# A four-tap convolution and one weight rounding moved to other items of an attention loop

## What was changed

The rounding of the fourth out-projection tile stands in ScalarE's `meanwhile` after item 5 (the sixth), not after item 1. The convolution's twelve pieces stand in VectorE's `meanwhile` after items 0 to 11, not after items 16 to 27; the semaphore `conv_ready` is raised after item 11, not after item 27. The instructions themselves are the same.

```diff
@@ ScalarE, attention: meanwhile(i) @@
-                    if i == 1:
+                    if i == 5:
                         round_tile(BASE[f"rec_in{l}"] + REC_TILES - 1 + 4)
@@ VectorE, attention: meanwhile(i) @@
-                    if 16 <= i < 28:
-
-                        tap, pair = (i - 16) // 3, (i - 16) % 3
+                    if i < 12:
+
+                        tap, pair = i // 3, i % 3
                         for c in range(2 * pair, 2 * pair + 2):
                             w = param(f"conv{l}", 6 * tap + c)
                             if tap == 0:
                                 ins = V.tensor_scalar(conv[:, c, :], cv[:, c, 0:T], w, None, ALU.mult)
                             else:
                                 ins = V.scalar_tensor_tensor(conv[:, c, :], cv[:, c, tap:tap + T], w, conv[:, c, :], ALU.mult, ALU.add)
-                        if i == 27:
+                        if i == 11:
                             ins.then_inc(S["conv_ready"], 1)
                         elif pair == 2:
                             link(ins)
```

## The computation

```python
def causal_dwconv(x, w):
    C = x.shape[-1]
    return lax.conv_general_dilated(x, w[:, None, :], window_strides=(1,), padding=[(w.shape[0] - 1, 0)],
                                    dimension_numbers=('NWC', 'WIO', 'NWC'), feature_group_count=C)

def gated_deltanet(pc, conv_w, a_log, dt_bias, o_norm):
    q, k, v, z, b_in, a_in = split_cols(pc.astype(jnp.float32), GDN_SPLITS)
    qkv = jax.nn.silu(causal_dwconv(jnp.concatenate([q, k, v], axis=-1), conv_w.astype(jnp.float32)))
    ...

def first_block(...):
    for l in range(DEPTH):
        x = x + 0.5 * swiglu(...)
        p = rms_norm(x, mix_norm[l]) @ w_in[l]
        pa, pb, pc = split_cols(p, GROUP_SPLITS)
        ya = dsa_attention(pa, att_q_norm[l], att_k_norm[l])
        ...
        yc = gated_deltanet(pc, gdn_conv[l], gdn_a_log[l], gdn_dt_bias[l], gdn_o_norm[l])
        x = x + jnp.concatenate([ya, yb, yc], axis=-1) @ w_out[l]
        ...
```

## Baseline

| what | value |
|---|---|
| time, median of 3 runs (lowest to highest) | 3452.07 us (3449.22 to 3455.37) |
| profiled execution, its own time | 3448.69 us |
| profiled execution, its span | 3446.9 us |
| PE busy | 3339.2 us (97%) |
| VectorE (DVE) busy | 1401.6 us (41%) |
| ScalarE (ACT) busy | 1263.0 us (37%) |
| GpSimd (POOL) busy | 1664.9 us (48%) |
| attention items of the first layer | about 553 to 612 us from the span's start |
| attention items of the second layer | about 1701 to 1765 us |

### Profiler output for the unedited kernel

The page is one execution under the profiler, slowest core; times in us unless marked ns, Lnnn a source line. Parts: engine busy times, 40 slices in busy tenths (PEclk is TensorE's granted clock), DMA queues, the critical chain, the costliest instruction groups (busy, mean ns, idle before and its releaser), DMA issues.

```text
span 3446.9 us, 47178 instructions
## 1 busy us (share of the span) xinstructions
PE 3339.2 (97%) x16868; PEld 2744.2 (80%) x16868; DVE 1401.6 (41%) x2731; ACT 1263.0 (37%) x1984; POOL 1664.9 (48%) x2046
## 2 busy tenths in 40 slices
PE   8999998899999999999979999999999999999999
PEld 7888776788888888887658888878767888878887
DVE  5431598855221422138787522214563110241100
ACT  4222436534222422234563422223533332343321
POOL 5765543005665566655400366654304555445554
PEclk9999999799999999999989999999999999999999
DMA  5443321103443344323210244432202222222222
GB/s 188 146 146 110 110 88 60 38 13 130 144 146 116 123 145 142 127 90 112 74 50 1 80 152 146 134 110 75 80 1 80 94 95 97 86 81 97 97 98 98
DMA packets 114416, 344.72 MB, mean 100 GB/s; under 512 B 13368, under 2 KB 28376, under 8 KB 114160
## 3 DMA queue, kind: packets, MB, share of 16 engines
q1 hardware_dynamic: 98016, 287.30, 25.3%
q10 hardware_dynamic: 16272, 55.65, 4.8%
HBM read 334.99 MB, written 6.85 MB: 99 GB/s over the span
## 4 chain that ended last, share of the span: by engine, by line
PE 89%; DVE 7%; ACT 2%; issue 1%; DMA 1%; SPq 0%; DVEq 0%; ACTq 0%
PE ps L2450 25%; PE ps L2452 24%; PE ps L2451 24%; PE ps L2473 1%; PE ps L2474 1%; PE ps L2478 1%; PE ps L2603 1%; PE ps L3237 1%; DVE mem L2041 1%; DVE mem L2042 1%; DVE core_mem L1883 1%; DVE mem L2040 1%; PE ps L2533 1%; PE ps L2537 1%; PE ps L2534 1%
## 5 line engine op out<-in xcount | busy, mean ns | idle before, releaser
L793 POOL TENSOR_TENSOR w_lo<-w_raw,w_hi 128x256 fp32r<-128x256 f32 x2032 | 1658.7, 848 | 1751.1 <-ACT w_hi L843 1744.3
L2450 PE MATMUL ps<-h_hi,w_hi 128*128 128x512 f32 x2608 | 1020.0, 391 | 0.9 <-ACT mem L1060 0.9
L2452 PE MATMUL ps<-h_hi,w_lo 128*128 128x512 f32 x2608 | 1015.9, 390 | 0.0
L2451 PE MATMUL ps<-h_lo,w_hi 128*128 128x512 f32 x2608 | 1015.7, 389 | 0.0
L843 ACT ACTIVATE w_hi<-w_raw 128x1024 fp32r<-128x1024 f32 x508 | 536.6, 1058 | 917.6 <-DMA w_raw<-in_tiles 903.6
L2450 PEld LDWEIGHTS ps<-h_hi,w_hi 128*128 128x128 f32 x2608 | 489.9, 188 | 113.2 <-issue 6.1
L2452 PEld LDWEIGHTS ps<-h_hi,w_lo 128*128 128x128 f32 x2608 | 489.9, 188 | 102.7
L2451 PEld LDWEIGHTS ps<-h_lo,w_hi 128*128 128x128 f32 x2608 | 489.9, 188 | 100.5
L2451 PE MATMUL ps<-a_lo,w_hi 128*128 (+1 forms) x1120 | 435.8, 389 | 0.0
L2452 PE MATMUL ps<-a_hi,w_lo 128*128 (+1 forms) x1056 | 410.9, 389 | 0.0
L2450 PE MATMUL ps<-a_hi,w_hi 128*128 (+1 forms) x1056 | 410.8, 389 | 0.0
(11 more groups left out here) (497 smaller groups left out, 3510.7 us busy)
## 6 DMA issues: line engine op xcount, KB each, us to landing
w_raw<-in_tiles SPq DMA_DIRECT2D x500, 512.0 KB, 3.3
ada_raw<-in_ada_tiles ACTq DMA_DIRECT2D x96, 512.0 KB, 3.3
mem<-mem SPq DMA_DIRECT2D x80, 64.0 KB, 2.1
w_raw<-turned_tiles SPq DMA_DIRECT2D x8, 512.0 KB, 3.9
x<-in_x_t SPq DMA_DIRECT2D x2, 1024.0 KB, 6.8
sq<-in_cond ACTq DMA_DIRECT2D x4, 512.0 KB, 4.2
mem<-gates SPq DMA_DIRECT2D x8, 256.0 KB, 4.1
turned_tiles<-in_tiles SPq DMA_DIRECT2D x4, 512.0 KB
```

What stands on the lines that cost most here:

```text
L793: ins = nc.gpsimd.tensor_tensor(w_lo[:, s, part], w_raw[:, s, part], w_hi[:, s, part].bitcast(F32), ALU.subtract)
L2450: nc.tensor.matmul(bank, wh, hi, start=first, stop=False, skip_group_check=True)
L2451: nc.tensor.matmul(bank, wh, lo, start=False, stop=False, skip_group_check=True)
L2452: return nc.tensor.matmul(bank, wl, hi, start=False, stop=last, skip_group_check=True)
```

## A guess before measuring

VectorE was taken to wait on ScalarE first, then bound, with TensorE also nearly full in the third stretch. Plus 6 and minus 4.5 us net plus 1.5 a layer, plus 3 for two: 3455 us, range 3448 to 3463.

## Measured

Change in run time: +0.17%.

With the change the kernel takes 3459.24 us (median of 22 runs, 3453.51 to 3464.24) against 3452.91 for the kernel before (22 runs beside them). The ratio is 1.0017, 95% interval 1.0011 to 1.0023: some 6 us slower, between 4 and 8.

What follows compares the result with a forecast made beforehand.

Steps and rivals of the forecast that it cites:

- In the first items VectorE waits because ScalarE, after item 1, waits for the tile and rounds it: First stretch: VectorE busy 4.05 us of 18, as ScalarE waits 1.58 us for the load and rounds for 1.06.
- Eight turns of the convolution, 10.3 us, fit into that idle time, and item 8 comes about when it did: Items 0 to 7: the first eight turns, 10.3 us, fill idle time about as long, so item 8 is not delayed.
- With the rounding's stall gone, VectorE paces the first steps: Items 0 to 7: without ScalarE's stall from the rounding, VectorE sets the length of the steps; no separate size given.
- Four turns behind items 8 to 11 cost 6 us, as VectorE is full there: Items 8 to 11: the last four turns, 6.0 us, fall where VectorE is full, adding 6 us a layer.
- The stretch behind item 16 shortens by 4.5 us, not by 16: Third stretch: 16 us of VectorE's work go, TensorE's 22.95 stay; 23.5 us in place of 28, 4.5 less.
- The earlier end of the convolution gives nothing: Behind the attention's items: no gain from ending the convolution earlier, as ScalarE still reads it after item 31.
- The way to clearly slower: TensorE's clock stays low past item 16: Third stretch at clock 0.81: two layers cost 11 us more, 3466 us; slower by over 0.2% had chance 0.18.

Runs made afterwards that it cites:

- the kernel with the rounding and one tap only: Kernel with the rounding alone moved behind item 5, with the convolution's three later taps left out: 3438.82 us, ratio 0.9953 to the kernel before.

## Afterwards

### Why the prediction was right in its total, and which of its terms were not

The forecast was 3455 us, a little slower and within 0.2%; measured were 3459.24 against 3452.91, ratio 1.0017 (1.0011 to 1.0023). The main cause of the outcome: the convolution, moved into the first twelve items, lengthens them by 12.2 us in the first layer and 9.7 in the second over a kernel with only the rounding moved, and gives back 2.4 and 3.8 us behind item 16; this eats all that the rounding's move wins. With the rounding alone moved the kernel took 3445.41 us, with the convolution alone 3459.14, with both 3459.24. So over a kernel that has only the rounding moved, the convolution's move costs some 14 us by the medians, and 12.6 by the stages of the profiles.

That the total came near is in part luck. The terms of the sum, both layers together, against the stages of the two profiles (the tail runs from the last step to the delta rule's first blocks):

| stage | forecast, us | measured, us |
|---|---|---|
| items 0 to 7 | 0 | +5.0 |
| items 8 to 11 | +12 | +9.8 |
| items 12 to 15 | 0 | 0.0 |
| items 16 to 31 | -9 | -6.2 |
| tail | 0 | -3.7 |
| sum | +3 | +4.8 |

Two terms came out dearer than forecast, by 5.0 and 2.8 us, and two cheaper, by 2.2 and 3.7, and they nearly cancel.

- *In the first items VectorE waits because ScalarE, after item 1, waits for the tile and rounds it.* Right. The stall was 1.58 + 1.06 = 2.64 us in the first layer and 1.90 + 1.06 = 2.96 in the second; moving the rounding alone shortened items 0 to 7 by 4.25 and 2.90 us. In the first layer that is more than the stall, and TensorE's granted clock in the stretch rose with it from 0.68 to 1.00; in the second it rose to 0.78.
- *Eight turns of the convolution, 10.3 us, fit into that idle time, and item 8 comes about when it did.* This is the step that was too kind. Items 0 to 7 took 13.3 and 13.1 us in place of 10.7 and 10.6, so 2.5 us a layer were missing. A part of it lies in the reading: the window of 18 us began 6 us ahead of item 0, and between the maxima of items 0 and 8 VectorE was idle for 10.72 - 2.04 = 8.7 us, not for the 14 that the window shows. The greater part is GpSimd. With the same rounding put behind item 20, where its subtraction does not run beside the two pairs of turns that it had slowed, items 0 to 7 took 11.4 and 11.65 us: about 1.6 us a layer less (two groups of four instructions take 2.74 us each there, and 3.20 and 3.68 in the change). The Trainium skill, GPSIMD Engine Reference, section Specifications, says that GpSimd shares its SBUF interfaces with VectorE and contends with VectorE instructions that have two SBUF inputs; the instruction of the three later taps has two, and the trace agrees, with these numbers.
- *With the rounding's stall gone, VectorE paces the first steps.* Right, and it means that the rounding's move wins nothing here: the convolution alone moved, with the stall still there, gave 12.95 and 13.09 us for items 0 to 7 and the same time as both. The stall's idle time is either taken out or filled, not both. That is why the two halves do not add up: minus 9 us and plus 5 us by the medians against before, yet together plus 6.
- *Four turns behind items 8 to 11 cost 6 us, as VectorE is full there.* Right in kind: 5.4 and 4.4 us. In the second layer VectorE had 1.4 us of idle time there before, and 0.4 us after. With these four turns put behind items 16 to 19 the stretch took 10.44 us again in the first layer, and 13.17 in the second, where 11.64 had been its length before.
- *The stretch behind item 16 shortens by 4.5 us, not by 16.* Right in kind, mis-sized: 2.4 and 3.8 us. The estimate, 23.5 us for eight steps, leaned on one step without the convolution that took 2.73; the eight took 3.2 us each in the first layer and 2.8 in the second. With three of the four taps left out altogether, 12 us of VectorE's work less, the stretch shortened by 3.4 and 3.5. TensorE was busy for 23.75 of the 25.33 us that were left in the first layer, and VectorE waited 3.16 and 2.43 us for ScalarE to copy the softmax factors.
- *The earlier end of the convolution gives nothing.* Not shown to be wrong, though the tail was shorter after the change, by 1.3 and 2.4 us. Its length went with TensorE's granted clock (16.14 us at 0.74 before and 14.80 at 0.81 after in the first layer, 17.24 at 0.76 and 14.86 at 0.81 in the second), and with the convolution ending as early but the rounding behind item 20 it took 16.34 us at 0.73 in the first layer and 14.63 at 0.84 in the second. Why the clock was higher there stays open.
- *The way to clearly slower: TensorE's clock stays low past item 16.* It fell, to 0.57 behind items 8 to 11, but was back at 1.00 in the stretch behind item 16, and the price of 11 us was not paid there.

The 4.8 us of the stages lie inside the interval of 4 to 8 us of the medians. The profiled spans differ by 12.8 us; of the rest, 2.3 us lie ahead of the first layer's item 0, and 6.6 between the second layer's tail and a point 50 us behind it, where TensorE's clock fell in the recurrences; all else together is 0.9 us shorter. The windows view from ScalarE's copy L1241 to its copy L1254, first of the kernel before, then of the change:

```profile
1822.52:1831.53 9.01, 8.77 (x87) 8.51 (x88) 8.53 (x33) 2.09 (x5) 0.00 (x0) 1.00 0.01 2
```

```profile
1826.72:1844.82 18.10, 15.71 (x86) 15.51 (x87) 13.53 (x54) 2.09 (x6) 0.00 (x0) 0.58 0.01 2
```

The same matmuls take 18.10 us in place of 9.01, at a granted clock of 0.58 in place of 1.00, mostly the lower of its two levels (1.2 GHz, where the higher is 2.4). Ahead of it, from the tail to L1241, TensorE had been granted 0.85 and been busy for 27.29 of 39.29 us; before the change 0.65, and 31.89 of 41.76. The change does not need to be there for it: in the first layer of the kernel with the rounding and one tap only, the same stretch took 17.32 us at 0.61. It is in the profiles of four of the seven kernels, in one layer each. Whether it comes more often with the change, one execution of each does not say; it stays open.

### What to carry to other kernels

Idle time on an engine can be spent once: before putting work into it, ask whether the stall that makes it goes away in the same change, and price each half of a change by itself. An engine that is full for a while pays every piece that is put there, while a stretch from which the same piece is taken gives back only down to the next chain, here 3.5 us for 12 us of VectorE's work. Measure idle time between the instructions that you move work between, not in a window of round numbers. And look at what GpSimd does at the new place: beside its subtraction the convolution's instructions took up to a third longer here, and its own took half as long again.

### What the runs showed of the hardware that was not expected

Beside GpSimd's subtraction, groups of four 128x512 `scalar_tensor_tensor` took 3.20 and 3.68 us, without it 2.74, and GpSimd's own four pieces 4.32 us, against 2.78 before the change, when VectorE was mostly idle. The first tap's `tensor_scalar` (128x512, one SBUF tensor as input) was slower beside it too: four took 2.60 us, where two took 0.87 without it.

A stall of ScalarE by 2.64 us cost 4.25 us of the stage where it also cost TensorE's clock: in the kernel with the stall TensorE was granted 0.68 of its clock there, in the one without it 1.00. Where the clock without the stall was 0.78, a stall of 2.96 us cost 2.90. The same eight items without the stall took 6.47 and 6.48 us at 1.00, and 7.70 and 7.74 at 0.78.

And a low clock lasted through steady work: in the recurrences behind the attention the change's 18.10 us at 0.58 had TensorE busy for 15.71 us, and from 1832 to 1844 us without a break, at 0.50.
